# Adaptation weights: none in qa, half-width blocks in gh, and alternating heads in the attention products

**Profile.** How to read it: one execution, slowest core, us unless ns; L and a number is a source line. 1 busy time by engine, 2 the same in 40 slices (tenths; PEclk the granted TensorE clock), 3 DMA queues, 4 the chain that set the end, 5 groups by cost and what they waited for, 6 DMA issues and landing times.

```text
span 2844.3 us, 42095 instructions
## 1 busy us (share of the span) xinstructions
PE 2656.9 (93%) x15034; PEld 2288.9 (80%) x15034; DVE 1793.2 (63%) x2166; ACT 1311.3 (46%) x1654; POOL 22.2 (1%) x32
## 2 busy tenths in 40 slices
PE   5889998999898899999999988998989999999998
PEld 5767777887787788888888877877878888888886
DVE  6867777767676655577555546445556675466664
ACT  2434445555543444444444444553455554455542
POOL 0000000000000000000000000010000000000000
PEclk8789998999999999999999999998989999999999
DMA  9877774554485466699656643553536556556554
GB/s 376 316 251 237 245 256 156 155 162 128 145 272 188 128 189 186 185 302 303 186 180 190 189 151 117 175 168 96 185 106 192 183 179 198 188 177 191 190 189 137
DMA packets 491939, 550.65 MB, mean 194 GB/s; under 512 B 18776, under 2 KB 448864, under 8 KB 491840
## 3 DMA queue, kind: packets, MB, share of 16 engines
q1 hardware_dynamic: 489840, 542.10, 59.2%
q0 software_dynamic: 2000, 7.22, 0.8%
HBM read 547.14 MB, written 2.11 MB: 193 GB/s over the span
## 4 chain that ended last, share of the span: by engine, by line
PE 75%; DVE 12%; ACT 5%; issue 5%; DMA 1%; SPq 1%; DVEq 0%; ACTq 0%; POOL 0%
PE psg L1561 69%; PE pss L1561 6%; DVE w_lo L1063 2%; ACT w_hi L648 2%; DVE gate_acc_mix L1044 1%; DMA raw<-in_w_in 1%; DVE first_acc L1141 1%; DVE sq L1100 1%; DVE X L1105 1%; SPq L512 0%; DVE sq L1097 0%; DMA stage<-in_w_ada 0%; DVE x_res L1417 0%; ACT X L690 0%; DVE proj L1027 0%
## 5 line engine op out<-in xcount | busy, mean ns | idle before, releaser
L1561 PE MATMUL psg<-X,w_hi 128*128 128x512 f32 x4768 | 1712.3, 404 | 45.1 <-issue 20.5
L1063 DVE TENSOR_TENSOR w_lo<-raw,w_hi 128x1024 fp32r<-128x1024 f32 x832 | 1007.7, 1226 | 781.1 <-ACT w_hi L648 772.4
L1561 PE MATMUL psg<-X,w_lo 128*128 128x256 f32 x4768 | 1327.2, 283 | 0.0
L648 ACT ACTIVATE w_hi<-raw 128x1024 fp32r<-128x1024 f32 x832 | 867.0, 1057 | 910.8 <-PE psg L1561 877.7
L1561 PEld LDWEIGHTS psg<-X,w_hi 128*128 128x128 f32 x4768 | 903.1, 191 | 262.1 <-issue 30.0
L1561 PEld LDWEIGHTS psg<-X,w_lo 128*128 128x128 f32 x4768 | 915.6, 192 | 14.7 <-issue 1.4
L1561 PE MATMUL psg<-hid,w_hi 128*128 128x512 f32 x1408 | 492.3, 394 | 0.0
L1561 PE MATMUL psg<-hid,w_lo 128*128 128x256 f32 x1408 | 387.9, 279 | 0.0
L1561 PEld LDWEIGHTS psg<-hid,w_hi 128*128 128x128 f32 x1408 | 262.0, 187 | 60.2
L1561 PEld LDWEIGHTS psg<-hid,w_lo 128*128 128x128 f32 x1408 | 264.0, 188 | 2.9
L633 ACT ACTIVATE half<-psg 128x512 f32<-128x512 f32 x205 | 119.0, 581 | 10.1 <-PE psg L1561 10.1
(11 more groups left out here) (284 smaller groups left out, 1612.7 us busy)
## 6 DMA issues: line engine op xcount, KB each, us to landing
raw<-in_w_in SPq DMA_DIRECT2D x212, 512.0 KB, 4.2
raw<-in_w_ffn_in SPq DMA_DIRECT2D x176, 512.0 KB, 3.9
raw<-in_w_up SPq DMA_DIRECT2D x176, 512.0 KB, 4.7
raw<-in_w_ffn_out SPq DMA_DIRECT2D x88, 512.0 KB, 4.6
raw<-in_w_down SPq DMA_DIRECT2D x88, 512.0 KB, 4.6
gate_w_mix<-in_w_ada SPq DMA_DIRECT2D x160, 256.0 KB, 4.8
stage<-in_w_ada SPq DMA_DIRECT2D x64, 512.0 KB, 10.4
raw<-in_w_out SPq DMA_DIRECT2D x64, 512.0 KB, 3.5
```

The lines of the kernel that those rows point to most:

```text
L648: nc.scalar.activation(w_hi[:, half_slot(j, p), :, :], raw[:, slot_of(j, p), :, :], ACT.Copy).then_inc(hi_ready, 1)
L1063: nc.vector.tensor_tensor(w_lo[:, hs, :, :], raw[:, slot_of(j, p), :, :], w_hi[:, hs, :, :].bitcast(F32), ALU.subtract).then_inc(raw_used, 1)
L1561: return nc.tensor.matmul(out_, l, r_, start=start, stop=stop)
```

**Starting point.**

| what | us |
|---|---|
| median of 3 runs | 2849.19 (2847.55 to 2849.65) |
| profiled execution, its own time | 2846.32 |
| profiled execution, span | 2844.3 |
| TensorE matmul busy | 2656.9 (93%) |
| TensorE weight load busy | 2288.9 (80%) |
| VectorE busy | 1793.2 (63%) |
| ScalarE busy | 1311.3 (46%) |
| mean granted TensorE clock | 0.958 of full speed |

**Computes.**

```python
mod = (c @ w_ada[l] + b_ada[l])[:, None, :]          # 2048 x 12288
shift1, scale1, gate1, shift2, scale2, gate2 = jnp.split(mod, N_MOD, axis=-1)
h = rmsnorm(x, g_pre_mix[l]) * (1.0 + scale1) + shift1
proj = h @ w_in[l]
q_a, k_a, v_a, q_h, f_h, i_h, g_h, gate_a, gate_h = jnp.split(proj, splits, axis=-1)
...
y_a = sliding_window_attention(qa, ka, va, attn_sinks[l]) @ w_attn_proj[l]
o_h = rmsnorm(hgrn2_recurrence(q_h, f_h, i_h, lb_table[l]), hg_norm[l])
y_h = (o_h * jax.nn.sigmoid(g_h)) @ w_hgrn_proj[l]
merged = jax.nn.sigmoid(gate_a) * y_a + jax.nn.sigmoid(gate_h) * y_h
x = x + gate1 * rmsnorm(merged @ w_out[l], g_post_mix[l])
h = rmsnorm(x, g_pre_ffn[l]) * (1.0 + scale2) + shift2
g_ffn, u_ffn = jnp.split(h @ w_ffn_in[l], 2, axis=-1)
x = x + gate2 * rmsnorm((silu(g_ffn) * u_ffn) @ w_ffn_out[l], g_post_ffn[l])
```

**Patch.** The product with `w_ada` is placed anew. qa carries none of it. hg has its 32 steps per iteration at uneven places (`HG_SPREAD`), the sum of its second block is made at place 3 of the next iteration and read at place 14, together with that of the first block; the two blocks use different columns of the bank, and the attention products no longer wait for `ada_out`. gh gets 16 steps per iteration at places 4 to 7, on blocks of 256 columns, with rings in memory that m1's operand held, so their loads wait for the end of m1. The loop of wh has its first iteration apart. In attention, one mask product of 384 columns stands for two of 128 and 256, and the query-key and the value products of two heads alternate.

```diff
         in_mix = gate_ring("mix", [RSTD_AT, LEVEL_AT + 2 * KB],
                            [T1 + n * KB for n in (16, 18, 20, 22, 30, 32)] + [T0 + 12 * KB, T0 + 28 * KB])
         in_out = gate_ring("out", [REG + 32 * KB], [REG + 38 * KB, REG + 40 * KB, LEVEL_AT, LEVEL_AT + 2 * KB])
         in_dn = gate_ring("dn", [REG + 56 * KB, REG + 58 * KB], [REG + n * KB for n in (60, 62, 64, 66)])
-        GATES = {"qa": in_mix, "hg": in_mix, "out": in_out, "dn1a": in_dn}
+        in_gh = gate_ring("gh", [T1], [T1 + n * KB for n in range(1, 9)], GATE_CB // 2)
+        GATES = {"hg": in_mix, "gh": in_gh, "out": in_out, "dn1a": in_dn}
...
-        def hg_spread():
-            return [1 + k // 2 for k in range(DT)] + [9 + k * 7 // DT for k in range(DT)]
+        HG_SPREAD = (1, 1, 2, 2, 3, 3, 3, 4, 4, 5, 6, 7, 8, 9, 9, 9, 10, 10, 10, 11, 11, 11, 12, 12, 12, 13, 13, 13, 14, 14, 15, 15)
+        GH_SPREAD = (4, 4, 4, 4, 4, 5, 5, 6, 6, 6, 6, 6, 7, 7, 7, 7)
         jobs = [
             Job("kv", 1, [wide(w_in, 0, DT, KA * P)]),
-            Job("qa", 2, [wide(w_in, 0, DT, 0, 2 * CW), wide(w_in, 0, DT, CW, 2 * CW)], spread(8)),
-            Job("hg", 4, [wide(w_in, 0, DT, t * P, CW) for t in (QH, FH, IH, GH)], hg_spread()),
+            Job("qa", 2, [wide(w_in, 0, DT, 0, 2 * CW), wide(w_in, 0, DT, CW, 2 * CW)]),
+            Job("hg", 4, [wide(w_in, 0, DT, t * P, CW) for t in (QH, FH, IH, GH)], HG_SPREAD),
             Job("m1", 4, [wide(w_in, 0, DT, GATE_A, 2 * CW), wide(w_attn, 0, 8, 0, 2 * CW),
                           wide(w_in, 0, DT, GATE_A + CW, 2 * CW), wide(w_attn, 0, 8, CW, 2 * CW)]),
-            Job("gh", 4, [wide(w_in, 0, DT, GATE_H, 2 * CW), wide(w_in, 0, DT, GATE_H + CW, 2 * CW)]),
+            Job("gh", 4, [wide(w_in, 0, DT, GATE_H, 2 * CW), wide(w_in, 0, DT, GATE_H + CW, 2 * CW)], GH_SPREAD, GATE_CB // 2),
...
-        LATE = {"m1": "hg", "up1b": "dn1a"}
+        LATE = {"m1": "hg", "wh": "gh", "up1b": "dn1a"}
 
         def sum_at(j, b):
 
-            return 13 if b < j.blocks - 1 else None
+            return 13 if b < j.blocks - 1 else 3 if j.name in ("hg", "gh") else 2
...
+                sp.dma_start(GATES[j.name][1][s][:, :], ada_v[:, k % DT, ds((j.blocks * i + b) * j.width + j.col0, j.width)]
...
+                if is_first(i) and j.name == "gh":
+                    sp.wait_ge(pe_chunk, J["m1"].h0 + J["m1"].iters * J["m1"].n)
...
-            def gate_result(m):
-
+            def gate_result(j, i, b):
+
+                m, t, t0 = j.m0 + j.blocks * i + b, j.width // P, (j.blocks * i + b) * (j.width // P) + j.col0 // P
                 dve.wait_ge(ada_mm, m + 1)
-                nc.vector.tensor_tensor(mod[:, ds(m * 4 + 4 * ADA_FIRST, 4)], pss[:, 3, 504:512:2],
-                                        par[:, ds(m * 4 + 4 * ADA_FIRST + PAR["b_ada"][0], 4)], ALU.add).then_inc(ada_out, 1)
+                nc.vector.tensor_tensor(mod[:, ds(t0, t)], pss[:, 3, 504 - 8 * b:504 - 8 * b + 2 * t:2],
+                                        par[:, ds(t0 + PAR["b_ada"][0], t)], ALU.add).then_inc(ada_out, 1)
...
-                        if j.ada and p == 3 and (j.name == "hg" or not is_first(i)):
-                            gate_result(j.m0 + j.blocks * i - 1)
+                        if j.ada and p == sum_at(j, j.blocks - 1) + (11 if j.name == "hg" else 1) and not is_first(i):
+                            gate_result(j, i - 1, j.blocks - 1)
                         if j.name in LATE and p == 3 and is_first(i):
-                            gate_result(J[LATE[j.name]].m0 + J[LATE[j.name]].iters * J[LATE[j.name]].blocks - 1)
-                        for b in range(j.blocks):
-                            if sum_at(j, b) is not None and p == sum_at(j, b) + 1:
-                                gate_result(j.m0 + j.blocks * i + b)
+                            gate_result(J[LATE[j.name]], J[LATE[j.name]].iters - 1, J[LATE[j.name]].blocks - 1)
+                        for b in range(j.blocks - 1):
+                            if p == sum_at(j, b) + 1:
+                                gate_result(j, i, b)
...
-            def gate_sum(acc):
-
-                for t in range(4):
-                    ins = mm(pss[:, 3, 504 + 2 * t:506 + 2 * t], acc[:, t * P:(t + 1) * P], ones[:, 0:2])
+            def gate_sum(acc, b, n):
+
+                for t in range(n):
+                    o = 504 - 8 * b + 2 * t
+                    ins = mm(pss[:, 3, o:o + 2], acc[:, t * P:(t + 1) * P], ones[:, 0:2])
...
-                        if j.ada and p == 2 and (j.name == "hg" or not is_first(i)):
+                        if j.ada and p == sum_at(j, j.blocks - 1) and not is_first(i):
...
                     pe.wait_ge(gate_used, j.a0 + i * len(j.ada) + DT * (b + 1))
-                    pe.wait_ge(ada_out, j.m0 + j.blocks * i + b)
-                    gate_sum(GATES[j.name][0][i if j.name == "qa" else b])
+                    if j.name == "hg":
+                        pe.wait_ge(ada_out, j.m0 + j.blocks * i + b - (b == 0))
+                    else:
+                        pe.wait_ge(ada_out, j.m0 + j.blocks * i + b)
+                    if j.name == "gh":
+                        pe.wait_ge(SH["rs"], i + 5)
+                    gate_sum(GATES[j.name][0][b], b, j.width // P)
...
                     if p == 4:
-                        pe.wait_ge(ada_out, 2 * b + J["hg"].m0)
                         pe.wait_ge(S1["lo"], b + 1)
                         pe.wait_ge(S1["qr"], b + 1)
                         pe.wait_ge(S1["kv_now"], b + 1)
                         for hh in range(4):
-                            rows = slice(HD1 * (hh % 2), HD1 * (hh % 2) + HD1)
+                            nc.tensor.matmul(pss[:, hh, 0:3 * P], ident_bf[:, :], band_bf[:, :], start=True, stop=False,
+                                             skip_group_check=True)
+                        for pair in range(2):
                             for a, (lo_, hi_) in enumerate(((0, P), (P, 3 * P))):
-                                o = pss[:, hh, lo_:hi_]
-                                mm(o, ident_bf[:, :], band_bf[:, lo_:hi_], True, False)
-                                ins = mm(o, qr[rows, hh // 2, a * P:(a + 1) * P], kd_now[rows, 0:hi_ - lo_], False, True)
+                                for hh in (2 * pair, 2 * pair + 1):
+                                    rows = slice(HD1 * (hh % 2), HD1 * (hh % 2) + HD1)
+                                    ins = nc.tensor.matmul(pss[:, hh, lo_:hi_], qr[rows, pair, a * P:(a + 1) * P],
+                                                           kd_now[rows, 0:hi_ - lo_], start=False, stop=True,
+                                                           skip_group_check=True)
                         ins.then_inc(S1["s"], 1)
...
                     if p == 13:
                         pe.wait_ge(S1["pto"], b + 1)
-                        for hh in range(4):
-                            r0 = HD1 * (hh % 2)
-                            o = pss[r0:r0 + HD1, 0, (hh // 2) * S:(hh // 2 + 1) * S]
-                            v0, v1 = (v_now[:, a, :] for a in range(2))
-                            mm(o[:, 0:P], v0, probs_t[:, hh, 0:P])
-                            mm(o[:, P:S], v0, probs_t[:, hh, P:2 * P], True, False)
-                            ins = mm(o[:, P:S], v1, probs_t[:, hh, 2 * P:3 * P], False, True)
+                        for pair in range(2):
+                            for n in range(3):
+                                for hh in (2 * pair, 2 * pair + 1):
+                                    r0 = HD1 * (hh % 2)
+                                    o = pss[r0:r0 + HD1, 0, pair * S:(pair + 1) * S]
+                                    ins = nc.tensor.matmul(o[:, P * (n > 0):P * (n > 0) + P], v_now[:, n // 2, :],
+                                                           probs_t[:, hh, n * P:(n + 1) * P], start=n < 2, stop=n != 1,
+                                                           skip_group_check=True)
                         ins.then_inc(S1["pv"], 1)
...
```

More of the change, by code:

```diff
@@ L125, with __init__ @@
 class Job:
-    def __init__(self, name, iters, groups, ada=()):
-        self.name, self.iters, self.groups, self.ada = name, iters, groups, list(ada)
+    def __init__(self, name, iters, groups, ada=(), width=GATE_CB):
+        self.name, self.iters, self.groups, self.ada, self.width = name, iters, groups, list(ada), width
         self.chunks = [g[2] // KC for g in groups]
@@ L226, in two_block_kernel, with gate_ring @@
         (u_h, full) = seq(REG + 34 * KB, *[(n, [P, 2, CW], F32) for n in ("u_h", "full")])
-        def gate_ring(name, accs, slots):
-            return ([place(f"gate_acc_{name}{n}", [P, GATE_CB], at=at) for n, at in enumerate(accs)],
-                    [place(f"gate_w_{name}{n}", [P, GATE_CB], at=at) for n, at in enumerate(slots)])
+        def gate_ring(name, accs, slots, width=GATE_CB):
+            return ([place(f"gate_acc_{name}{n}", [P, width], at=at) for n, at in enumerate(accs)],
```

(33 more changed lines are left out.)

**Estimate beforehand.** TensorE was taken as the bound where the change acts, VectorE second. hg's 40 us, less 8 given back and 5 in gh, with nothing for qa, left some 28 us net: 2821 us, range 2806 to 2840.

**After the run.** About level: a run takes 0.34% less time than it did.

The kernel after takes 2839.34 us (median of 7 runs, 2837.56 to 2839.51), the kernel before beside it 2849.19 us. The ratio is 0.9966, with a 95% interval of 0.9954 to 0.9977: 9.85 us faster. The profiled executions lie closer together, 2846.32 us before and 2839.51 us after.

A forecast was written before the change was run, and what follows sets the result against it.

The forecast's parts named there:

- the price of the steps in gh: gh, second half of each turn: 64 added VectorE steps cost about 1 to 2 us per turn, 5 us in all.
- The point where I put the delay: gh: score masking stands behind seven of the added steps, and TensorE needs the reduced scores one chunk later.
- Nothing was counted for qa: qa: the 32 steps taken out are not waited for by TensorE, so no gain was counted.
- The net of hg: hg: 40 us gained in four turns, less some 8 us given back by VectorE.
- The wait for the last sum: hg, before the attention products: TensorE's wait for VectorE's read of the last adaptation sum goes, 2.5 us per turn.
- The products: hg attention: wide masks and alternating row halves let two heads overlap, 8.2 us to 3 to 3.5, about 5 less per turn.
- clock on top: hg, matmuls around the attention products: 1 to 2 us more per turn if the clock then stays up.
- The four steps fewer at places 5 to 8: hg, VectorE: 3 us less ahead of the probabilities, counted as 1 us per turn because TensorE also arrives earlier.
- The giving back: hg: VectorE gets no less work while the turn shortens, so some 8 us of the gain return.
- The strongest way to a slower kernel: Clock falls, heads do not overlap, hg gives only 12 us; VectorE bounds gh, 5 us a turn: 2857 us; slower: 0.06.

**Why the prediction was wrong.**

The forecast was 2821 us in a range of 2806 to 2840, 28 us faster. The direction was right and the measured 2839.34 us lies at the range's upper end, but the gain was 9.85 us, about a third.

**The main cause: the price of the steps in gh was set at 5 us and is 28.** I read the idle 3.4 us of VectorE ahead of a split as slack that work placed behind it could use, and the sum counted the new steps, 8 us per iteration, as nearly hidden. That idle time is a leg of a loop: VectorE's addition of a finished group releases ScalarE's sigmoid; ScalarE, in order, makes the sigmoid and then the next high part; VectorE waits for that high part, and TensorE for what both make for the next head. A step between a split and the addition makes the loop longer by nearly its full length: the second half of an iteration grew by 7.7 or 7.8 us for 8.1 us of steps in three of four, and by 5.0 in the last. gh went from 119.6 to 147.7 us for 32 us of steps. When the steps computed 2 columns instead of 256 the kernel took 2821.4 us; with the loads left out and the full steps kept it stayed at 2839.1 us; and with the very same 64 steps moved behind the additions, into the two idle stretches, it took 2811.6 us, with gh back at 121.0 us. So the measured outcome is 38 us gained ahead of m1, less 28 us in gh, nearly all of them due to where the steps stand (1.5 us of them stay when they are moved). The Trainium skill, in "Perfetto Trace Analysis", section "Optimization Strategy", says to find the gaps on the engine in question and what semaphore and which instruction ends each; the trace of the kernel before agrees, with 3.41 us ended by ScalarE's high part. One step more, to VectorE's own addition, for which ScalarE had waited 6.19 us in that trace, would have shown the loop; in the kernel after that wait is 14.0 us.

**The point where I put the delay was wrong too.** The prediction said that the masking of the scores stands behind seven of the steps. It stands at place 1, ahead of all of them; behind seven steps stand the next head's decay products, and TensorE's wait for them grew from 2.0 us in all to 9.6 us.

**Nothing was counted for qa, and it gave 9.5 us.** Its steps were judged by TensorE's waits and found idle. TensorE was through with qa's last chunk at 170.7 us instead of 178.5, 7.8 us earlier: the wait for the rotated keys fell from 3.4 to 1.0 us and a sum of 1.7 us left qa; the rest, 3.7 us, fits the matmuls of 0.41 us instead of 0.28 that the trace of before has from about 157 to 163 us, behind the 3.4 us wait. What is left of the 9.5 us is VectorE, whose additions came less far behind TensorE. Besides, the longest wait for a sum in hg, 6.15 us in its first iteration, was for the reading of qa's last sum, which is no longer made. No run emptied qa alone, so how much of hg's gain needs an empty qa is not shown.

**The net of hg came near, its terms did not.** The forecast was 32 us after giving some back; 28.2 us were measured.
- The wait for the last sum was set at 2.5 us per iteration; the four waits were 6.15, 2.27, 2.27 and 0.76 us, so the one that was read stood for a mean of 2.9. With the late reading and the free bank columns, but the old places and the products head by head, hg took 267.4 us against 287.0: 4.9 us per iteration. The 11.4 us of waits are gone, and in three of four iterations so is the fall of the clock inside the products: 5.7 us each instead of 8.1, 8.2 and 7.2. That run too has no steps in qa.
- The products were set to shorten by 5 us per iteration, with 1 to 2 us of clock on top. They took 2.3 us instead of 8.2, so they shortened by somewhat more than forecast. But 2.5 us of that difference belong to the clock, which stayed up in three of four iterations with the products head by head and the old places of steps too, and much of the rest became a wait for the probabilities. (Of the matmuls behind the products only the first took 0.79 us; the others up to 348.7 us took 0.63, at the low clock too.) Put back head by head, the products cost 5.7 us of kernel time in all (2845.0 against 2839.3 us), or 13.5 us with the old places of steps (2849.2 against 2835.6 us).
- The four steps fewer at places 5 to 8 were set to bring the probabilities earlier, 1 us net per iteration. With the old places put back hg was 2.4 us shorter, not 4 us longer. With the products head by head the new places gained 2.3 us. Traces of one and the same hg code differ by up to 3 us. They are worth nothing that these runs can tell from zero, though their lead does show: head by head the wait for the probabilities was 6.0 us in all with them and 13.6 without.

**The giving back was the right idea with no mechanism under it.** I took 8 us for VectorE being fuller. What the trace shows is that TensorE's wait for the probabilities grew from 13.9 to 21.3 us, 7.4 us; that the size fits is luck. What exactly paces the stretch from the products to the probabilities, and why the new places are no better there with alternating heads, stays open: the steps of 0.75 us at places 5 to 8 alone would be 12 us, and putting them back did not cost that.

The strongest way to a slower kernel had the right second half (5 us per iteration in gh, where 7 were paid) but needed hg to give only 12 us.

**What to carry to other kernels.**

An idle stretch of an engine is room only for work placed in that stretch: find what ends it, and what that in turn waited for. If the chain comes back to the same engine, work behind the gap lengthens the loop by nearly its full length, and the same work ahead of the wait, behind the instruction that releases the other engine, is nearly free: 28 us for 64 steps or 1.5 us for the same 64. And price a shorter product on TensorE by the next wait behind it, not by its own length.

**What the runs showed of the hardware.**

Products that use 64 rows of the array sped up by more than two when they alternated between the halves and stood together behind the masks. At full clock the query-key products took about 1.05 us per head in order (0.42 and 0.63 us from start to start, in the run with the old places of steps and the products head by head), 4.2 us for four heads; alternating, with the masks ahead of them in one piece, all sixteen instructions took 1.58 us. The Trainium skill, "TensorE: Matmul & The Clock Gate", section "Part 3: Packing small matmuls — row/col tiling", has matmuls on different row groups run concurrently, with which a factor of two agrees. For what lies above two, "TensorEngine Tiling (Array Packing)" of the Trainium skill, section "Key Properties", says that a change of tiling mode drains the engine; the order in use before changed between 128-row masks and 64-row products fifteen times, the new one once. No run separates that part from the rest.

In the third iteration of the kernel before the granted clock fell from 0.99 of full speed to 0.50, 1.2 GHz, inside the products, behind a wait of 2.27 us. It stayed at 1.00, 2.4 GHz, through the same products in the second iteration of the run with the old places and the products head by head, with no wait ahead. Elsewhere it fell all the same: with the new places and the products head by head, a product of 256 columns went from 0.70 to 1.22 us within the second, the third and the fourth iteration, with 1.41, 1.42 and 0.05 idle us ahead of the products. So the wait is not all that lowers it. With the heads alternating it stayed up inside the products of all four iterations.
